# First pass of w_down cast into the ring and stored from there; a new order of loads in the opening

### What is the reference?

```python
# x: (16, 2048, 1024) float32; one layer
h = rms_norm(x, norm1_g)
lru_x, lru_gate, q, k, v = split(h @ w_in)            # five times 512 columns
lru_h = rg_lru(causal_dwconv(lru_x, ...), ...)        # scan over positions
out_a = gelu(lru_gate) * lru_h
out_b = rms_norm(softmax1(q, k) @ v - lam * softmax2(q, k) @ v) * (1 - lambda_init)   # block-causal
x = x + concat(out_a, out_b) @ w_out
h = rms_norm(x, norm2_g)
gate, val = split(h @ ffn_w_up)                       # twice 3072 columns
x = x + (gelu(causal_dwconv(gate, ...)) * val) @ ffn_w_down    # 3072 x 1024
return rms_norm(x, final_norm_g)
```

### What was edited?

The DRAM-to-DRAM casts of w_down are gone. In the first pass over a slab of w_down a DMA of GpSimd's queue reads float32 and writes bf16 into the ring slot, and SyncE then stores the slot to DRAM for the later groups. In the opening, the second slab (q) is staged in eight of the nine `tL` buffers of the scan, where x of group 1 was before; x of group 1 is loaded behind the third slab (v) into the `xp` buffers that group 0 gives back, by a chain of its own that goes on with the further loads of x. The second half of the first slab is cast by ScalarE.

```diff
+        def stage_load_l(i):
+            sl = []
+            for d in range(8):
+                sl.append((yield get("L")))
+            assert sl == list(range(sl[0], sl[0] + 8))
+            for half in range(2):
+                a_ = sl[4 * half]
+                yield ("dma", "sp", tL[:, a_:a_ + 4, 0:G],
+                       wa_d[i, :, half * 2048:half * 2048 + 2048].rearrange("p (a b) -> p a b", a=4), [],
+                       b_L[a_:a_ + 4], 1 << 20)
+                staged[(i, half)] = sl[4 * half:4 * half + 4]
+                yield mark(("st", i, half))
+
+        def x_chain():
+            for g in range(1, NPRE):
+                yield from x_load("n1", g)
+            yield from x_loader()
+
         def opening():
             yield from x_load("n1", 0)
             yield ("dma", "sp", prm[:, 0:nsmall], par_d[:, 0:nsmall], [], [b_prm], 64 << 10)
             for half in range(2):
-                yield from stage_load(3, half)
-            sl = []
-            for d in range(8):
-                sl.append((yield get("L")))
-            for i in range(4):
-                a_, b_ = sl[2 * i], sl[2 * i + 1]
-                assert b_ == a_ + 1
-                yield ("dma", "sp", tL[:, a_:a_ + 2, 0:G], x_d[1, :, 2 * i:2 * i + 2, :], [], [b_L[a_], b_L[b_]],
-                       512 << 10)
-            xslots[("n1", 1)] = sl
-            yield mark(("n1", 1))
+                yield from stage_load(slabs[0][1], half)
+            yield from stage_load_l(slabs[1][1])
+            for half in range(2):
+                yield from stage_load(slabs[2][1], half)
+            yield ("go", x_chain(), P_D)
+            yield need(("n1", 1))
+            yield ("dma", "sp", prm[:, nsmall:], par_d[:, nsmall:], [], [b_bias], 512 << 10)
             yield ("dma", "sp", stg[:, 0:nst], stg_d, [], b_stage, 128 * nst * 4)
-            yield ("dma", "sp", prm[:, nsmall:], par_d[:, nsmall:], [], [b_bias], 512 << 10)
             yield mark(("pre_dma",))
             for n, (kind, i) in enumerate(slabs):
-                if n in fresh and i != 3:
+                if n in fresh and n > 2:
                     for half in range(2):
                         yield from stage_load(i, half)
                 if n == n_pre - 1:
-                    for g in range(2, NPRE):
-                        yield from x_load("n1", g)
-                    for i in range(8):
-                        yield ("go", down_cast(i), P_D)
-                    yield ("go", x_loader(), P_D)
...
+                        if n == 0 and half == 1:
+                            yield o_act(2048, lambda e, dst=dst, src=src: e.activation(out=dst, in_=src, func=AF.Copy),
+                                        b_src, b_rv(r))
+                        else:
+                            yield o_pool(2048, lambda e, dst=dst, src=src: e.tensor_copy(out=dst, in_=src), b_src,
+                                         b_rv(r), two=False)
...
+                elif b_sd[i].w is None:
+                    yield ("dma", "pool", ring[:, r, 0:3072], wd_d[i], [], [b_ring[r]], 3 << 19,
+                           {"max_dma_last_dim": 4096})
+                    yield ("go", store_down(i, r), P_D)
                 else:
-                    yield need(("dcast", i))
                     yield ("dma", "sp", ring[:, r, 0:3072], sd_d[i], [b_sd[i]], [b_ring[r]], 3 << 18)
...
-        def down_cast(i):
-            yield ("dma", "pool", sd_d[i], wd_d[i], [], [b_sd[i]], 3 << 19, {"max_dma_last_dim": 4096})
-            yield mark(("dcast", i))
+        def store_down(i, r):
+            yield ("dma", "sp", sd_d[i], ring[:, r, 0:3072], [b_ring[r]], [b_sd[i]], 3 << 18)
```

More of the change, by code:

```diff
@@ L1189, in loader @@
                         sb = staged[(i, half)]
[L1190 to L1194, removed]
+                        dst = rv(r)[:, half * 2048:half * 2048 + 2048]
+                        if isinstance(sb, list):
+                            src, b_src = tL[:, sb[0]:sb[0] + 4, 0:G], b_L[sb[0]:sb[0] + 4]
+                            dst = dst.rearrange("p (a b) -> p a b", a=4)
+                        else:
+                            src = xp[:, 4 + 2 * sb:6 + 2 * sb, :, :].rearrange("p a b c -> p (a b c)")
+                            b_src = b_x[4 + 2 * sb] + b_x[5 + 2 * sb]
+                        if n == 0 and half == 1:
+                            yield o_act(2048, lambda e, dst=dst, src=src: e.activation(out=dst, in_=src, func=AF.Copy),
+                                        b_src, b_rv(r))
+                        else:
+                            yield o_pool(2048, lambda e, dst=dst, src=src: e.tensor_copy(out=dst, in_=src), b_src,
+                                         b_rv(r), two=False)
+                        if isinstance(sb, list):
+                            for s_ in sb:
+                                yield put("L", s_)
+                        else:
+                            yield put("st", sb)
                     if n == max(fresh):
```

### What did one profiled run look like?

How to read it: one execution, slowest core, us unless ns; L and a number is a source line. 1 busy time by engine, 2 the same in 40 slices (tenths; PEclk the granted TensorE clock), 3 DMA queues, 4 the chain that set the end, 5 groups by cost and what they waited for, 6 DMA issues and landing times.

```text
span 1934.3 us, 32122 instructions; the slowest of 8 cores (1915.1 to 1934.3 us)
## 1 busy us (share of the span) xinstructions
PE 1727.8 (89%) x9458; PEld 837.0 (43%) x9458; DVE 1126.3 (58%) x2136; ACT 1074.1 (56%) x1876; POOL 583.7 (30%) x809
## 2 busy tenths in 40 slices
PE   4774799599999989999999989999999998997996
PEld 1332344244444544444444444444444554543442
DVE  6753688327773367635884388625784167623741
ACT  3463577137782478833782277625785467932631
POOL 3523455332521214303440336112530212212201
PEclk9986899799999999999999999999999999998998
DMA  8998688434434326244634453433524334342542
GB/s 266 234 184 214 201 279 280 135 130 158 147 132 168 115 88 196 105 152 138 217 121 163 148 168 142 170 126 124 197 106 158 126 115 137 115 169 98 175 135 104
DMA packets 54569, 306.44 MB, mean 158 GB/s; under 512 B 5760, under 2 KB 5888, under 8 KB 30720
## 3 DMA queue, kind: packets, MB, share of 16 engines
q1 hardware_dynamic: 51200, 298.10, 46.6%
q0 software_dynamic: 3200, 6.29, 2.6%
HBM read 273.96 MB, written 42.99 MB: 164 GB/s over the span
## 4 chain that ended last, share of the span: by engine, by line
PE 80%; issue 5%; DVE 5%; ACT 5%; DMA 3%; POOL 1%; SPq 0%; DVEq 0%; ACTq 0%; POOLq 0%
PE pb L718 40%; PE pb L742 17%; PE pb L734 6%; PE pb L1004 5%; PE pb L1038 5%; PE pb L726 2%; PE pb L1253 2%; DMA xp<-wa 2%; ACT aT L815 1%; PE pb L562 1%; DMA tL<-x 1%; ACT PT L1026 1%; DVE H L603 1%; POOL tN L594 1%; DVE ob L1080 1%
## 5 line engine op out<-in xcount | busy, mean ns | idle before, releaser
L718 PE MATMUL pb<-H,ring 128*128 128x512 bf16 x3784 | 883.4, 385 | 53.5 <-ACT tL L834 22.6
L718 PEld LDWEIGHTS pb<-H,ring 128*128 128x128 bf16 x3784 | 362.6, 99 | 479.0 <-issue 104.3
L1026 ACT ACTIVATE PT<-pb 128x512 bf16<-128x512 f32 (+3 forms) x640 | 316.4, 533 | 312.0 <-PE pb L1004 195.7
L594 POOL TENSOR_TENSOR tN<-tN 128x512 f32<-128x512 f32 x161 | 206.3, 1282 | 543.0 <-ACT tN L583 537.9
L742 PE MATMUL pb<-aT,ring 128*128 128x512 bf16 x1536 | 340.5, 379 | 0.9 <-DVE aT L940 0.9
L953 DVE TENSOR_TENSOR xp<-pb,xp 128x512 f32<-128x512 f32 x128 | 88.4, 691 | 352.3 <-PE pb L742 234.7
L742 PEld LDWEIGHTS pb<-aT,ring 128*128 128x128 bf16 x1536 | 148.9, 98 | 177.8 <-issue 5.4
L1004 PE MATMUL pb<-qz,KT 128*128 128x512 bf16 (+3 forms) x640 | 190.8, 349 | 28.8 <-ACT PT L1026 26.1
L1038 PE MATMUL pb<-Va,PT 128*128 128x129 bf16 x2176 | 191.2, 221 | 26.8 <-DVE tO L1074 22.0
L940 DVE TENSOR_TENSOR aT<-pb,aT 128x512 bf16<-128x512 f32 x192 | 131.0, 685 | 119.3 <-PE pb L718 102.4
L1038 PEld LDWEIGHTS pb<-Va,PT 128*128 128x128 bf16 x2176 | 153.4, 98 | 99.1 <-issue 34.0
(11 more groups left out here) (95 smaller groups left out, 1518.4 us busy)
## 6 DMA issues: line engine op xcount, KB each, us to landing
ring<-wa SPq DMA_DIRECT2D x128, 1024.0 KB, 4.9
ring<-wd SPq DMA_DIRECT2D x64, 768.0 KB, 4.2
xp<-wa SPq DMA_DIRECT2D x38, 1024.0 KB, 8.5
xp<-x SPq DMA_DIRECT2D x64, 512.0 KB, 8.6
wa<-ring SPq DMA_DIRECT2D x17, 1024.0 KB, 11.2
out<-xp SPq DMA_DIRECT2D x32, 512.0 KB, 6.0
wd<-wd POOLq DMA_DIRECT2D x8, 768.0 KB, 80.6
tL<-x SPq DMA_DIRECT2D x4, 512.0 KB, 18.6
```

Of the source, the lines that this page charges most:

```text
L594: yield o_(G, lambda e: e.tensor_tensor(out=tN[:, acc, :], in0=tN[:, acc, :], in1=tN[:, sq, :], op=ALU.add), [b_N[acc], b_N[sq]], [b_N[acc]])
L718: last = e.matmul(banks[bank][:], lhsT=rv(r)[:, kk * 512 + c * 128:kk * 512 + (c + 1) * 128], rhs=hd[0][:, kk, :], start=(kk == 0), stop=( ...
L1026: yield o_act(N, lambda e: e.activation(out=PT[:, p, 0:N], in_=banks[bank][:, 0:N], func=AF.Exp), [b_ps[bank]], [b_PT[p]], "exp")
```

### What were the times without the change?

| | us |
|---|---|
| time, median of 3 runs (1935.06 to 1939.55) | 1935.11 |
| the profiled execution's own time | 1935.9 |
| its span, slowest core (all cores: 1915.1 to 1934.3) | 1934.3 |
| PE busy | 1727.8 (89%) |
| DVE busy | 1126.3 (58%) |
| ACT busy | 1074.1 (56%) |
| POOL busy | 583.7 (30%) |

### What happened to the run time?

The edit saved 0.8% of the run time.

The changed kernel takes 1921.86 us (median of four; the three undisturbed ones took 1920.27 to 1922.08) against 1936.28 us for the kernel before (median of four, measured together; the 1935.11 of the table above is of the first three): a ratio of 0.992 with a 95% interval of 0.9901 to 0.994. It is 14.4 us faster by the medians and 15.5 us by the ratio (11.6 to 19.2). Some executions here and in the experiments were lengthened by a disturbance that the change has no part in; ratios are of undisturbed executions on the same chip, and where a median holds disturbed ones the ratio is the number to read.

What follows compares the result with a forecast made beforehand. PE was taken to bound most of the span, but half slabs of float32 weights the first 200 us. Second slab 6 plus stall 19 minus casting into the ring 8 gave 17 us won, so 1918 us, range 1903 to 1933.

Steps and rivals of the forecast that it cites:

- What bounds the stretch: First 200 us: half slabs of float32 weights decide when PE goes on; PE itself binds most of the remaining span.
- About 6 us won: Opening: second slab, in the ring only at 38.6 us, loads ahead of x of group 1, sparing PE's 5.3 us wait.
- About 19 us: From 55 us on: without casts of w_down, most of PE's 18.0 and 5.3 us idle is won, about 19 us.
- 8 us: Around 375 to 440 us: cast plus store exceed a unit's PE time, 7 us lost; GpSimd's queue waits, 1 us more.
- The way to the other side: First w_down pass: casting loads take 18 us each, PE loses 36 us over six units, 1955 us; slower had chance 0.09.

### Why was the prediction right?

The forecast was 1918 us within 1903 to 1933, faster with a chance of 0.80. The kernel takes 1921.9 us, 14.4 us less than before, with 17 forecast. The main cause of the gain is that the eight DRAM-to-DRAM casts of w_down no longer share the DMA engines with the half slabs that PE waits for between 50 and 165 us, nor with the stores and loads of x beside them. With only these casts moved, and the old opening, the kernel had a ratio of 0.9936 to the kernel before, 12.4 of the 1936.3 us; with the casts dropped altogether it had 0.9927. With the new opening alone it was 0.9972, with an interval (0.9929 to 1.0014) that holds 1. That the sum came so near is in part luck: its two larger terms were both too large, with opposite signs.

**What bounds the stretch: right.** It was said that half slabs of float32 weights decide the pace of PE in the first 200 us. On core 7 a half slab of 1 MB took 24.0 us from issue to landing between 50 and 165 us, and 9.0 us once the casts were gone (7.3 with only the casts moved), while the longest wait of GpSimd for one fell from 20.7 to 2.4 us. The chain of waits up to the first w_out held half slabs on seven of the eight cores, one of 35.5 us on core 7; once the casts were gone it held no transfer between 53 and 180 us on any core, with either opening.

**"About 6 us won" by the second slab: right in kind, and the sum hid how it hangs on the other half.** PE starts v 14 us earlier (38.1 against 52.0 us, median of the cores), more than twice the forecast. Of that, 4.4 us are left at the first w_out when the casts are moved (159.4 against 163.8 us), and 3 us of the time (0.9936 against 0.992, a difference inside the two intervals, so its size is not fixed). With the casts left in their old place the lead is lost: PE is early, but the transfers behind are not (a store that GpSimd waits for took 31 to 38 us on six cores), and w_out starts at 174.9 us. The prediction added the two terms as if each held alone.

**"About 19 us" for the stall: the cause was right, the size too large.** This is the mis-sized step. The whole price of the DRAM-to-DRAM casts is 14.1 us under the old opening, by the kernel without any cast (ratio 0.9927, interval 10.3 to 17.8 us), and 11.6 us under the new one, between the two kernels with them in place and without any cast (0.9972 and 0.9912; 15.4 us by the means of their executions, 1938.3 and 1922.9 us). Two things were missed. The rows were those of one core, the slowest: it started w_out at 175.2 us, but the median core at 166.8 and the earliest at 157.7. Its wait of 20.7 us for a half slab was its own; on the other seven the longest was 12.1 us. After the change all eight start w_out between 158.2 and 160.5 us. And behind the stall stands another limit. PE now waits for the attention and the scan of group 0, in the chain of waits of the kernel after:

```profile
151.22 0.71 DVE qz L770
151.95 0.23 DVE sm L1068
152.21 0.57 DVE tO L1073
...
157.62 0.70 DVE ob L1097
158.46 0.60 PE pb L1107 x4
159.14 0.70 ACT mixT L1113
159.97 3.57 PE pb L743 x8
```

Between the last q, k or v products and the first w_out nothing in this chain is a DMA: it goes through the scalings and the reciprocal on VectorE, step behind step. So by this chain faster transfers would bring nothing more there; no run tested it, for the kernel with no casts and the new opening, whose w_out starts at the same 159.4 us, has the same transfers up to there.

**"8 us" lost to casting into the ring: too large, by a factor of four or five.** Without any cast the time is lower by 1.6 us under the new opening (0.9912 against 0.992) and by 1.7 under the old one (0.9927 against 0.9936; at most 3.0 between any two of their executions). Each cast took 11.8 us to land and its store 8.2 in the median, more than the 6 us of PE for a unit, as forecast. But the first three were issued at 321.7, 330.5 and 364.8 us, two of them well before the first unit at 364.1, and w_out lies between units five and six. From 320 to 450 us PE waited once for a cast into the ring, for 1.6 us on one core of the eight. The timeline of PE of the kernel after shows the units close together (the products of w_down and the first of w_out):

```profile
364.11 5.34 PE L751 MATMUL pb<-aT,ring 128*128 128x512 bf16 x24
...
369.73 5.34 PE L751 MATMUL pb<-aT,ring 128*128 128x512 bf16 x24
...
375.79 5.34 PE L751 MATMUL pb<-aT,ring 128*128 128x512 bf16 x24
...
382.48 5.34 PE L751 MATMUL pb<-aT,ring 128*128 128x512 bf16 x24
...
389.16 5.34 PE L751 MATMUL pb<-aT,ring 128*128 128x512 bf16 x24
...
394.77 1.89 PE L743 MATMUL pb<-mixT,ring 128*128 128x512 bf16 x8
```

From the first unit to the w_out behind the fifth it takes 30.7 us; before, it took 29.4. Ahead of them the first casts share the engines with x of the next group, which now stands in the chain (kernel after, 310 to 350 us):

```profile
318.06 1.74 PE pb L727 x8
320.26 14.89 DMA xp<-x
335.29 1.19 POOL tN L585
```

In the kernel before, no DMA stands at this place of the chain on this core; on all cores, a load of x of 7.9 to 14.9 us stands there on four of eight before, and one of 14.9 to 16.8 us on seven of eight after. What of the 1.6 us belongs to which place was not measured apart. The Trainium skill, "DMA: Bandwidth & Descriptors", section "Anatomy of one DMA — SWDGE (gpsimd) path", gives about 2.0 us plus the bytes at 436 per ns for a transfer of GpSimd's queue; an estimate from it for the 1.5 MB read is 5.6 us. The eight casts measured here, with other transfers under way, took 6.9 to 17.1 us, and 11.8 in the median is twice that, so the formula gives a floor here and not a time.

**The way to the other side** was that each cast would run at the 18 us of the contended ones, and PE would lose some 6 us on each of six units. It did not: where they now stand the median landing is 11.8 us, and the longest of the eight 17.1.

So the terms were 6 + 19 - 8 = 17 us; in the order dropping the casts, casting into the ring, new opening, the ratios 0.9927, 0.9936 and 0.992 make them 14.1, -1.7 and 3.1, or 15.5; the last two are no larger than the noise of the ratios. The errors of the two large terms went against each other. No run tried the casts at another place with the rest unchanged, so it is not shown where between 165 and 320 us they would cost least.

### What carries over to other kernels?

Background transfers are free only where nothing that an engine waits for lies in the same DMA engines: look at the time to landing of the urgent loads in that stretch, not at the bytes moved, and move bulk work into a stretch whose operands are fetched ahead. Don't size a stall on the slowest core alone: compare the start of the same operation on all cores, and look what waits behind the stall. Two changes in one stretch are to be tried apart and together; here the new opening was worth nothing that could be measured without the other half.

### What did the runs show of the hardware?

In these traces the bytes counted did not tell how much of the DMA engines' time a cast takes. The DMA queues from 50 to 165 us (core 7), of the kernel before and then of the kernel after (packets, MB, share of the 16 engines' time):

```profile
q1 hardware_dynamic: 2948, 17.26, 55.2%
```

```profile
q1 hardware_dynamic: 3744, 23.07, 66.6%
```

With the 5.82 MB and 41.7% of the casting queue shown further up, the kernel before moved 23.1 MB in 97% of the engines' time, and the kernel after as much in two thirds of it. As counted (the bf16 side alone) the casts moved 0.14 MB for each per cent of the engines' time, the plain transfers beside them 0.31.

Part of the lead comes late, and some of that is the clock. In the median of the cores the lead at the second w_out (group 1) is 7.6 us and at the last matmul 13.3 us, though on core 7 PE's waits from 600 us on are the same in both traces to within 1 us. In one stretch of core 7 the lead grows from 12.9 to 13.8 us over the same sequence of products; the stretches of busy time, before and then after (columns: stretch, length, busy us of PE, PEld, DVE, ACT and POOL, granted clock, DMA share, GB/s):

```profile
1190.00:1225.00 35.00, 32.69 (x174) 15.48 (x173) 32.01 (x62) 32.27 (x55) 7.00 (x23) 0.95 0.30 107
```

```profile
1195.00:1200.00 5.00, 2.69 (x16) 1.15 (x15) 4.85 (x11) 4.59 (x10) 0.31 (x1) 0.99 0.28 116
1200.00:1205.00 5.00, 5.00 (x17) 1.93 (x16) 5.00 (x11) 4.10 (x8) 1.99 (x4) 0.67 0.00 0
```

```profile
1178.00:1213.00 35.00, 32.05 (x177) 15.34 (x175) 32.39 (x65) 33.17 (x54) 7.84 (x22) 1.00 0.33 121
```

The granted clock is 0.95 in one and 1.00 in the other: part of the stretch before ran at the lower of the two levels, 1.2 instead of 2.4 GHz. It fell behind three waits of PE (0.62, 0.36 and 1.33 us), and the eight matmuls behind them took 2.98 us. In the kernel after the same three waits stand before the same matmuls, the clock did not fall, and they took 1.89 us. So the waits alone do not decide it. The Trainium skill, "TensorE: Matmul & The Clock Gate", section "Part 1: The HAM clock gate (the "warmup" mystery)", has the clock throttled by default and released by activity; the trace of the kernel after agrees in kind, with 0.75 granted between 150 and 200 us, where PE was busy for 35.9 of 50 us, and 1.00 between 400 and 450, where it was busy for 48.4. Of the four experiments, the kernel with the new opening and no casts gained in the same way (from 12.4 to 16.3 us), those with the old opening hardly did (6.2 to 7.5 and 7.1 to 7.3 us), and the one with the new opening and the DRAM-to-DRAM casts did not (from 4.2 to 4.4 us behind the kernel before). So the late gain stands only where both the opening is new and these casts are gone. The granted clock from 600 to 1880 us is 0.99 on all eight cores of those two kernels, and 0.98 on six of eight in the kernel before. Each is one traced execution, and why the clock stays up in later groups was not isolated and stays open.
